# GpSimd issues the gather of the fifth expert ahead in front of each scatter instead of behind it

## The chip, the cores and the metric

The kernel runs on one core of one Trainium2 chip. The metric is the device time of one execution in microseconds; what is reported is the median of several executions. Before the change that median is 1120.4 us, from three executions between 1119.38 and 1122.89 us.

## The reference

What is computed is one decoder layer over 512 tokens of width 1024, in float32. The attention half ends in `x1 = x + merged @ w_out`. The half that this change touches is the mixture of experts behind it: every token goes to 8 of 64 experts, and each expert is a small SwiGLU network of inner width 256.

```python
x1  = x + (sig(gA) * (yA @ w_proj_a) + sig(gB) * (yB @ w_proj_b)) @ w_out
h2  = rmsnorm(x1, g_ffn)
scores  = sigmoid(h2 @ w_router)
top_idx = top_k(scores + router_bias, 8)
top_w   = scores[top_idx] / sum(scores[top_idx]) * 2.5        # the gates
for e in range(64):
    hmid = silu(h2 @ w_gate_e[e]) * (h2 @ w_up_e[e]) * gates[:, e]
    routed += hmid @ w_down_e[e]
out = x1 + shared_swiglu(h2) + routed
```

With 512 tokens, 8 choices and 64 experts, one expert gets 64 tokens on average.

## The kernel before

All queues are written out by hand: each engine has its own program, and semaphores tie them together. After the attention half comes a stage of four items for the shared expert (SH = 4, one for each tile of 128 tokens), and then 64 items, one for each routed expert. "Expert k" below is routed expert k, and "step" is the work of one item on an engine.

For every routed expert:

- TensorE finds its tokens: a product of a one-hot matrix with a table (line 1842) gives token numbers and gates, and VectorE reads them out of PSUM into `idxg` (line 1401) and `gate` (line 1402, which signals `idx_ready`). This is done four experts ahead: the numbers of expert k + 5 come out in the step of expert k + 1.
- GpSimd gathers the rows of these tokens from `hn_dram` in HBM into one of four buffers `xg` (line 596). Numbers that stand for "no token" are out of bounds and move nothing.
- TensorE turns the gathered rows (line 1849), ScalarE and VectorE split them and the weights into a high and a low part (lines 962, 953, 1426, 1433, 903, 1444), and TensorE multiplies gate and up (line 1821), then down (line 1835). The transpose for expert k + 1 stands between gate and up of expert k and down of expert k - 1.
- ScalarE copies the result from PSUM into one of two buffers `y` (line 921). It waits first until the scatter of the expert two before has landed, since that one read the same buffer.
- GpSimd scatters `y` into the output with addition (line 602). A scatter waits until the one before it has landed, because two experts may add to the same row.

The weights, three loads of 1 MB for each expert, are issued by SyncE (line 500) into four buffers.

GpSimd's queue sets the order around the change. It runs strictly in order. First it issues five gathers, for experts 0 to 4. Then `pair(k, u)` is called for k = 0 to 58, with k = 4 to 55 in a hardware loop, and after that the last five scatters. Before each gather and each scatter stands a small instruction of GpSimd's own, `take_turn` (line 592), which waits for the one before it and then signals; it is numbered, and the numbers are the `5 + 2 * k` and `6 + 2 * k` of the change. `gather_k(k, ...)` waits for `xT_psum` (the buffer's former rows have been turned) and `idx_ready` (the token numbers are there). `scatter_k(k, ...)` waits for `y_ready`, `idx_kept` (ScalarE has kept a copy of the token numbers, line 967) and `scattered` (the scatter before has landed).

Of the kernel before, what the change touches and what calls it, by code (L numbers as in the profile page):

```python
# [50 lines left out]
def layer(nc, x, g_mix, w_in, q_norm_a, k_norm_a, q_norm_b, k_norm_b, rel_bias, b_forget, w_gate, b_gate,  # L51
# [98 lines left out]
    with ctx:  # L150
# [194 lines left out]
        def after(eng, s, n):  # L345

            if not isinstance(n, int) or n > 0:
                eng.wait_ge(s, n)
# [209 lines left out]
        @block.gpsimd  # L558
        def _(pool):
            nc.gpsimd.memset(minus_half[:], -0.5).then_inc(pool_set, 1)  # L560
            pool.wait_ge(pool_set, 1)

            def root(dst, src, n, width):

                pool.wait_ge(mean_ready, n)
                nc.gpsimd.tensor_tensor(dst, src, minus_half[:, 0:width], ALU.pow).then_inc(rnorm_ready, 1)  # L566

            n = 0
            for t in range(NT):
                n += 1  # L570
                root(hn_r[:, t:t + 1], hn_ms[:, t:t + 1], n, 1)
            for q in range(B_UNITS):
                if makes_qk(q):
                    n += 1
                    root(rnorm[:, q % 2, :], mean[:, q % 2, :], n, HB)
            for t in range(NT):
                n += 1
                root(hn_r[:, t:t + 1], hn_ms[:, t:t + 1], n, 1)


            pool.wait_ge(hn_stored, 16 * NT)
            for b in range(2):
                pool.wait_ge(tr_ready[b], uses[b])
            for i in range(4):
                nc.gpsimd.memset(xg[i], 0.0).then_inc(pool_set, 1)
            pool.wait_ge(pool_set, 5)
            last_row = pool.to_reg(N - 1)

            def take_turn(before):

                after(pool, turns, before)
                nc.gpsimd.tensor_tensor(turn[:], minus_half[0:16, 0:1], minus_half[0:16, 0:1], ALU.add).then_inc(turns, 1)  # L592

            def gather(slot, before, done):
                take_turn(before)
                pool.indirect_dma_start(out=xg[slot], out_offset=None, in_=hn_dram,  # L596
                                        in_offset=bass.IndirectOffsetOnAxis(idxg[slot][:, 0:1], 0),
                                        bounds_check=last_row, oob_is_err=False).then_inc(done, 16)

            def scatter(slot, idx, before, done):  # L600
                take_turn(before)
                pool.indirect_dma_start(out=out_rows, out_offset=bass.IndirectOffsetOnAxis(idx[:, 0:1], 0),  # L602
                                        in_=y[slot], in_offset=None, bounds_check=last_row, oob_is_err=False,
                                        compute_op=ALU.add).then_inc(done, 16)

            def gather_k(k, slot, before):
                after(pool, xT_psum, k - 3)
                pool.wait_ge(idx_ready, k + 1)
                gather(slot, before, gathered[slot])

            def scatter_k(k, u, before):
                pool.wait_ge(y_ready, 2 * (SH + k + 1))
                pool.wait_ge(idx_kept, k + 1)
                after(pool, scattered, 16 * k)
                scatter(u % 2, idxs[u], before, scattered)

            for k in range(5):
                gather_k(k, k % 4, k)
            for b in based:
                pool.wait_ge(b, 8 * SH)  # L620

            def pair(k, u):
                scatter_k(k, u, 5 + 2 * k)
                gather_k(k + 5, (u + 1) % 4, 6 + 2 * k)

            for k in range(4):
                pair(k, k)
            with pool.Fori(1, (E - 5) // 4) as m:
                for u in range(4):
                    pair(4 * m + u, u)  # L630
            for k in range((E - 5) // 4 * 4, E - 5):
                pair(k, k % 4)
            more = pool.value_load(rounds_i[0:1, 0:1], min_val=0, max_val=ROUNDS - 1)
            for k in range(E - 5, E):
                scatter_k(k, k % 4, 5 + 2 * (E - 5) + k - (E - 5))
            pool.wait_ge(scattered, 16 * E)

            with pool.If(more > 0):
                with pool.Fori(0, more * E) as it:
                    pool.wait_ge(o_idx, it + 1)  # L640
                    gather(0, 2 * E + 2 * it, o_gathered)
                    pool.wait_ge(o_y, it + 1)
                    scatter(0, idxg[0], 2 * E + 2 * it + 1, o_scattered)
                    pool.wait_ge(o_scattered, 16 * it + 16)
            with pool.Else():
                pass
# [1362 lines left out]
```

## Time and profile before

| | |
|---|---|
| median of three executions | 1120.4 us (1119.38 to 1122.89) |
| profiled execution, its own time | 1125.33 us |
| its span in the trace | 1123.3 us |
| TensorE matmul busy | 1089.0 us, 97% |
| VectorE busy | 881.5 us, 78% |
| ScalarE busy | 738.1 us, 66% |
| GpSimd busy | 326.3 us, 29% |
| 64 gathers, line 596 | 103.9 us, 1623 ns each |
| 64 scatters, line 602 | 110.4 us, 1725 ns each |
| 128 turns, line 592 | 101.6 us, 794 ns each |

The profiled execution is one execution with the hardware profiler on; its own time is 4.9 us above the median. The first 440 us or so are the attention half. The routed experts fill the time from about 480 us to the end. In the lower half of the table a duration is that of the instruction on GpSimd, for a gather or a scatter the issue alone: the transfer lands later. The granted TensorE clock is full in nearly the whole span.

### The profile page before, as it was taken

To read this page: it belongs to the slowest core of one execution; us is meant where nothing else is said; L and a number is where in the kernel's file an instruction comes from. 1 tells how busy PE (TensorE), PEld (TensorE's weight loads), DVE (VectorE), ACT (ScalarE), POOL (GpSimd) and SP (SyncE) were. 2 spreads that over 40 slices of the span, in tenths; PEclk is the share of its full clock that TensorE was granted. 3 is DMA by queue.
4 is the path that set the end of the run, shared out by engine and by line. 5 is a ranking of instruction groups with operands and counts; after the bars stand their busy time and mean duration, and the time that the engine had idled before them with its cause. 6 is when DMAs were issued, how large, how long until landed. Compare 5 with 4: busy or idle time off the path is not lost.

```text
span 1123.3 us, 19070 instructions
## 1 busy us (share of the span) xinstructions
PE 1089.0 (97%) x5809; PEld 894.5 (80%) x5809; DVE 881.5 (78%) x1405; ACT 738.1 (66%) x1304; POOL 326.3 (29%) x293
## 2 busy tenths in 40 slices
PE   7999999999999999999999999999999999999995
PEld 6789978777777887478888788888888788888884
DVE  6544385578766835589999999999998999999993
ACT  5434465444446422268888888888888888888883
POOL 1221021000000001126336633333344545534543
PEclk9999999999999999999999999999999999999998
DMA  7243211421522185459999999999999999999962
GB/s 245 77 110 111 81 52 63 150 76 48 159 77 95 62 341 209 171 229 400 374 383 377 376 376 392 381 371 369 375 374 376 380 365 369 375 382 376 376 202 36
DMA packets 69704, 284.69 MB, mean 253 GB/s; under 512 B 16611, under 2 KB 19179, under 8 KB 44700
## 3 DMA queue, kind: packets, MB, share of 16 engines
q1 hardware_dynamic: 51228, 250.50, 57.3%
q0 software_dynamic: 18432, 33.61, 12.8%
q8 instruction: 26, 0.43, 0.2%
q14 instruction: 18, 0.15, 0.0%
HBM read 279.79 MB, written 37.81 MB: 283 GB/s over the span
## 4 chain that ended last, share of the span: by engine, by line
DMA 49%; PE 32%; DVE 7%; issue 5%; POOL 3%; ACT 2%; POOLq 1%; SPq 0%; ACTq 0%; DVEq 0%
DMA out<-arena,idxs 48%; PE bank L1647 21%; PE bank L1795 3%; POOL turn L592 2%; PE bank L1591 2%; PE bank L1809 2%; DVE w_lo L1082 1%; ACT arena L782 1%; DMA arena<-in_w_in 1%; DVE gu_parts L1433 1%; PE bank L1703 1%; PE bank L1716 1%; PE bank L1905 1%; ACT w_hi L681 1%; PE bank L1692 1%
## 5 line engine op out<-in xcount | busy, mean ns | idle before, releaser
L1821 PE MATMUL bank<-gu_parts,xT_parts 128*128 128x512 f32 x1280 | 339.0, 395 | 3.3 <-DVE xT_parts L1426 1.6
L1821 PEld LDWEIGHTS bank<-gu_parts,xT_parts 128*128 128x128 f32 x1280 | 235.3, 188 | 51.0 <-DVE xT_parts L1426 2.7
L1835 PE MATMUL bank<-w_lo 128*128 128x512 f32 x804 | 201.5, 399 | 1.0 <-DVE w_lo L1439 1.0
L592 POOL TENSOR_TENSOR turn<-minus_half 16x1 f32<-16x1 f32 x128 | 101.6, 794 | 345.8 <-DMA out<-arena,idxs 292.7
L1835 PEld LDWEIGHTS bank<-w_lo 128*128 128x128 f32 x804 | 146.3, 188 | 29.7 <-DVE w_lo L1439 1.1
L1647 PE MATMUL bank<-w_hi,hT_hi 128*128 128x512 f32 (+1 forms) x320 | 125.0, 391 | 2.3 <-DVE w_lo L1082 2.3
L1647 PE MATMUL bank<-w_hi,hT_lo 128*128 128x512 f32 (+1 forms) x320 | 122.5, 383 | 0.0
L1647 PE MATMUL bank<-w_lo,hT_hi 128*128 128x512 f32 (+1 forms) x320 | 122.1, 382 | 0.0
L602 POOL DMA_INDIRECT out<-arena,idxs x64 | 110.4, 1725 | 26.7 <-issue 23.8
L1433 DVE TENSOR_TENSOR gu_parts<-arena_x,gu_parts 128x1024 fp32r<-128x1024 f32 x96 | 117.0, 1218 | 1.3 <-ACT gu_parts L953 1.2
L1433 DVE TENSOR_TENSOR gu_parts<-arena,gu_parts 128x1024 fp32r<-128x1024 f32 x96 | 117.0, 1219 | 0.0
L596 POOL DMA_INDIRECT arena<-hn_dram,idxg x64 | 103.9, 1623 | 13.9 <-issue 11.2
L921 ACT ACTIVATE arena<-bank 128x512 f32<-128x512 f32 x128 | 73.2, 598 | 51.3 <-DMA out<-arena,idxs 38.8
L1082 DVE TENSOR_TENSOR w_lo<-arena,w_hi 128x512 fp32r<-128x512 f32 (+1 forms) x112 | 69.1, 668 | 46.5 <-ACT w_hi L681 46.5
L953 ACT ACTIVATE gu_parts<-arena_x 128x1024 fp32r<-128x1024 f32 x96 | 101.9, 1062 | 3.3 <-PE bank L1821 3.3
L953 ACT ACTIVATE gu_parts<-arena 128x1024 fp32r<-128x1024 f32 x96 | 101.9, 1061 | 0.4 <-PE bank L1821 0.2
L1821 PE MATMUL bank<-gu_more,xT_parts 128*128 128x512 f32 x256 | 89.4, 390 | 0.0
L681 ACT ACTIVATE w_hi<-arena 128x512 fp32r<-128x512 f32 (+1 forms) x112 | 61.4, 605 | 28.6 <-PE bank L1647 18.2
L566 POOL TENSOR_TENSOR hn_r<-hn_ms,minus_half 128x1 f32<-128x1 f32 x8 | 4.4, 554 | 250.8 <-DVE hn_ms L1058 250.8
L1444 DVE TENSOR_TENSOR w_lo<-arena,w_lo 128x1024 fp32r<-128x1024 f32 x64 | 75.4, 1219 | 0.9 <-ACT w_lo L903 0.9
L1444 DVE TENSOR_TENSOR w_lo<-arena_x,w_lo 128x1024 fp32r<-128x1024 f32 x64 | 75.4, 1220 | 0.6 <-ACT w_lo L903 0.6
L1849 PEld LDWEIGHTS bank<-cst,arena 128*128 128x128 f32 x512 | 66.6, 192 | 11.4 <-DMA arena<-hn_dram,idxg 4.3
(226 smaller groups left out, 1958.4 us busy)
## 6 DMA issues: line engine op xcount, KB each, us to landing
arena<-in_w_gate_e SPq DMA_DIRECT2D x32, 1024.0 KB, 8.9
arena<-in_w_up_e SPq DMA_DIRECT2D x32, 1024.0 KB, 12.3
arena<-in_w_down_e SPq DMA_DIRECT2D x32, 1024.0 KB, 7.4
arena_x<-in_w_gate_e SPq DMA_DIRECT2D x32, 1024.0 KB, 9.0
arena_x<-in_w_up_e SPq DMA_DIRECT2D x32, 1024.0 KB, 12.2
arena_x<-in_w_down_e SPq DMA_DIRECT2D x32, 1024.0 KB, 7.1
arena<-in_w_in SPq DMA_DIRECT2D x14, 1024.0 KB, 5.4
arena<-in_w_gate SPq DMA_DIRECT2D x8, 1024.0 KB, 5.8
```

What stands on the lines that cost most here:

```text
L592: nc.gpsimd.tensor_tensor(turn[:], minus_half[0:16, 0:1], minus_half[0:16, 0:1], ALU.add).then_inc(turns, 1)
L596: pool.indirect_dma_start(out=xg[slot], out_offset=None, in_=hn_dram, in_offset=bass.IndirectOffsetOnAxis(idxg[slot][:, 0:1], 0), bounds_c ...
L602: pool.indirect_dma_start(out=out_rows, out_offset=bass.IndirectOffsetOnAxis(idx[:, 0:1], 0), in_=y[slot], in_offset=None, bounds_check=la ...
L681: nc.scalar.activation(split_of(w_hi, c, j), raw_of(c, j), ACT.Copy).then_inc(split_hi, 1)
L921: return nc.scalar.activation(y[n][:, h * 512:(h + 1) * 512], psY[h][:], ACT.Copy)
L953: nc.scalar.activation(gu_hi[c].rearrange("p g j c -> p g (j c)"), wgu[slot][:, :, PER * c:PER * (c + 1), :].rearrange("p g j c -> p g (j ...
L1082: nc.vector.tensor_tensor(split_of(w_lo, c, j), raw_of(c, j), split_of(w_hi, c, j).bitcast(f32), ALU.subtract).then_inc(split_lo, 1)
L1433: nc.vector.tensor_tensor(flat(gu_lo[c]), flat(raw_part), flat(gu_hi[c]).bitcast(f32), ALU.subtract).then_inc(gu_lo_ready, 1)
L1444: return nc.vector.tensor_tensor(low[:, :, cols], wd[slot][:, :, cols], high[:, :, cols].bitcast(f32), ALU.subtract)
L1647: last = nc.tensor.matmul(psD[n % 2][:, 0:chunk_cols(c)], left, right, start=(j == 0 and k == 0), stop=(j == ND - 1 and k == 2))
L1821: last = nc.tensor.matmul(out_, a[:, PER * c + j, :], b[c][:, :, j, :], start=(c == 0 and j == 0 and i == 0), stop=(c == CHUNKS - 1 and j ...
L1835: last = nc.tensor.matmul(psY[h][0:rows, :], midT[n][a][:, j, 0:rows], w[b][:, j, h * 512:(h + 1) * 512], start=(j == 0 and k == 0), stop= ...
```

## The change

In `pair`, the gather of expert k + 5 is issued before the scatter of expert k instead of after it. The turn numbers are exchanged with them. Nothing else is changed: the waits of each of the two, the buffers and the number of instructions are the same.

```diff
             def pair(k, u):
-                scatter_k(k, u, 5 + 2 * k)
-                gather_k(k + 5, (u + 1) % 4, 6 + 2 * k)
+                gather_k(k + 5, (u + 1) % 4, 5 + 2 * k)
+                scatter_k(k, u, 6 + 2 * k)
```

On GpSimd the first pairs stand right behind the five gathers. This is the difference there (`-` before, `+` now; `out_0` is the output, and `idxg` and `idxs` carry the number of their buffer, which is the expert's number modulo 4):

```order
 L596 DMA arena<-hn_dram,idxg0 128x1024
-L592 TENSOR_TENSOR turn<-minus_half 16x1 [waits idx_kept,y_ready,turns,based1,based0]
+L592 TENSOR_TENSOR turn<-minus_half 16x1 [waits idx_ready,xT_psum,turns,based1,based0]
+L596 DMA arena<-hn_dram,idxg1 128x1024
+L592 TENSOR_TENSOR turn<-minus_half 16x1 [waits turns,idx_kept,y_ready]
 L602 DMA out_0<-arena,idxs0 512x1024
 L592 TENSOR_TENSOR turn<-minus_half 16x1 [waits turns,idx_ready,xT_psum]
-L596 DMA arena<-hn_dram,idxg1 128x1024
+L596 DMA arena<-hn_dram,idxg2 128x1024
```

The gather of expert 5 (`idxg1`) now stands ahead of scatter 0, and behind scatter 0 comes the gather of expert 6 (`idxg2`).

In the loop, GpSimd had this at the start of a round of four pairs (k a multiple of 4):

```order
L613 REGISTER_ALU [waits y_ready]
L348 REGISTER_ALU [waits idx_kept]
L348 ISA [waits scattered]
L592 TENSOR_TENSOR turn<-minus_half 16x1 [waits turns]
L602 DMA out_0<-arena,idxs0 512x1024
L348 REGISTER_ALU
L608 REGISTER_ALU [waits xT_psum]
L348 REGISTER_ALU [waits idx_ready]
L592 TENSOR_TENSOR turn<-minus_half 16x1 [waits turns]
L596 DMA arena<-hn_dram,idxg1 128x1024
```

And it now has this:

```order
L608 REGISTER_ALU [waits xT_psum]
L348 ISA [waits idx_ready]
L592 TENSOR_TENSOR turn<-minus_half 16x1 [waits turns]
L596 DMA arena<-hn_dram,idxg1 128x1024
L612 ISA
L613 REGISTER_ALU [waits y_ready]
L348 REGISTER_ALU [waits idx_kept]
L348 REGISTER_ALU [waits scattered]
L592 TENSOR_TENSOR turn<-minus_half 16x1 [waits turns]
L602 DMA out_0<-arena,idxs0 512x1024
```

Scatters and gathers alternate as before. What has moved is the pairing: the gather that follows scatter k was that of expert k + 5 and is now that of expert k + 6. The queues of the other engines and of SyncE are unchanged.

## Rows read from the trace of the kernel before

**Rows 1.** The page's chain that ended last, shares of the span by engine.
```profile
DMA 49%; PE 32%; DVE 7%; issue 5%; POOL 3%; ACT 2%; POOLq 1%; SPq 0%; ACTq 0%; DVEq 0%
```

**Rows 2.** Waits from 520 to 1090 us: total us, times, longest us.
```profile
POOL turn L592 <- DMA out<-arena,idxs: 282.2, 59, 8.0
ACT arena L921 <- DMA out<-arena,idxs: 38.8, 37, 2.4
...
PEld bank L1849 <- DMA arena<-hn_dram,idxg: 4.3, 5, 1.3
```

**Rows 3.** Timeline, TensorE's transposes: start us, us, instruction [idle before <-releaser].
```profile
646.01 1.15 PE L1849 MATMUL bank<-cst,arena 128*128 128x128 f32 x8 [1.52 <-DMA arena<-hn_dram,idxg]
...
665.18 1.05 PE L1849 MATMUL bank<-cst,arena 128*128 128x128 f32 x8
674.70 1.05 PE L1849 MATMUL bank<-cst,arena 128*128 128x128 f32 x8
...
1056.38 1.16 PE L1849 MATMUL bank<-cst,arena 128*128 128x128 f32 x8 [0.90 <-DMA arena<-hn_dram,idxg]
...
1094.80 1.05 PE L1849 MATMUL bank<-cst,arena 128*128 128x128 f32 x8
```

**Rows 4.** All 64 gathers (line 596), then all 64 scatters (line 602).
```profile
DMA to landing us min/median/max: 3.1/9.8/14.1
...
DMA to landing us min/median/max: 4.7/8.8/10.7
```

**Rows 5.** Timeline of ScalarE from 1066 to 1084 us, line 921.
```profile
1080.17 1.09 ACT L921 ACTIVATE arena<-bank 128x512 f32<-128x512 f32 x2 [1.67 <-DMA out<-arena,idxs]
```

**Rows 6.** Timeline of GpSimd from 628 to 643 us.
```profile
631.22 5.83 POOL L592 TENSOR_TENSOR turn<-minus_half 16x1 f32<-16x1 f32 x1
...
639.05 0.44 POOL L592 TENSOR_TENSOR turn<-minus_half 16x1 f32<-16x1 f32 x1 [0.82 <-DMA out<-arena,idxs]
```

**Rows 7.** Timeline of VectorE from 628 to 640 us.
```profile
630.57 0.28 DVE L1402 TENSOR_SCALAR gate<-bank 128x1 f32<-128x1 f32 x1
...
631.23 2.36 DVE L1444 TENSOR_TENSOR w_lo<-arena_x,w_lo 128x1024 fp32r<-128x1024 f32 x2
...
636.91 0.47 DVE L1410 SCALAR_TENSOR_TENSOR arena_x<-arena_x,gate,bank 128x256 f32<-128x256 f32 x1
```

**Rows 8.** Timeline of GpSimd from 649 to 679 us.
```profile
651.56 0.58 POOL L592 TENSOR_TENSOR turn<-minus_half 16x1 f32<-16x1 f32 x1
...
669.36 0.59 POOL L592 TENSOR_TENSOR turn<-minus_half 16x1 f32<-16x1 f32 x1
```

**Rows 9.** Timeline of VectorE from 648 to 675 us.
```profile
651.22 0.28 DVE L1402 TENSOR_SCALAR gate<-bank 128x1 f32<-128x1 f32 x1
...
670.29 0.28 DVE L1402 TENSOR_SCALAR gate<-bank 128x1 f32<-128x1 f32 x1
```

**Rows 10.** Timeline of GpSimd from 596 to 612 us.
```profile
601.46 7.08 POOL L596 DMA_INDIRECT arena<-hn_dram,idxg  x1 [0.24 <-issue]
```

**Rows 11.** Chain of waits: start us, us, what; a scatter from issue to landing.
```profile
505.99 9.32 DMA out<-arena,idxs
...
599.56 9.27 DMA out<-arena,idxs
...
610.29 9.25 DMA out<-arena,idxs
```

**Rows 12.** Timeline of VectorE from 486 to 508 us, line 1402.
```profile
487.79 0.28 DVE L1402 TENSOR_SCALAR gate<-bank 128x1 f32<-128x1 f32 x1
...
506.10 0.28 DVE L1402 TENSOR_SCALAR gate<-bank 128x1 f32<-128x1 f32 x1
```

**Rows 13.** Timeline of GpSimd from 488 to 522 us.
```profile
488.15 0.42 POOL L592 TENSOR_TENSOR turn<-minus_half 16x1 f32<-16x1 f32 x1 [14.10 <-DVE gate L1402]
...
515.92 5.84 POOL L592 TENSOR_TENSOR turn<-minus_half 16x1 f32<-16x1 f32 x1 [2.15 <-DMA out<-arena,idxs]
521.92 1.60 POOL L602 DMA_INDIRECT out<-arena,idxs  x1 [0.16 <-POOL turn L592]
```

## Prediction

> **What bounds the kernel now.** I read the chain of waits first. DMA holds 49% of the span [rows 1], and the page's next line gives 48% to the scatters; in the expert stage the chain goes from scatter to scatter, each issued when the one before has landed. A scatter lands 8.8 us after its issue in the median [rows 4], and the scatter at 599.56 us, landed at 608.83, is followed by the next at 610.29 [rows 11]. That is 1.46 us from landing to issue, at other places somewhat less, so one expert costs this chain between 9.5 and 10.3 us.
>
> TensorE comes second. Its transposes mark one step each: 9.52 us between two undisturbed ones (665.18 and 674.70), but 448.79 / 46 = 9.76 us on average between 646.01 and 1094.80 [rows 3]. So it loses 0.24 us in each step, 11 us in these 46. The list of waits names two causes. ScalarE waits for scatters to land before it may overwrite a result buffer (38.8 us in 37 times), and passes on what exceeds its slack. And TensorE's weight loads wait for gathered rows, 4.3 us in 5 times [rows 2]. The first is the scatter chain's brake: GpSimd spends 282.2 us, 59 times, waiting for scatters to land [rows 2], so results have long been ready and the landing decides.
>
> Last come the timelines of GpSimd and VectorE, for what makes a gather late. A turn at 631.22 us takes 5.83 us, until 637.05. VectorE runs from 631.23 to 636.91 without a break, lines 1444 and 1433, and the turn ends when line 1410 begins [rows 6, 7]. The gather behind that turn is the one for which TensorE waits 1.52 us at 646.01 [rows 3]. Where the turn starts early enough it is harmless: at 651.56 it takes 0.58 us [rows 8].
>
> **The change part by part.** No instruction, byte or semaphore is added or removed, and scatters and gathers still alternate on GpSimd. Every gather moves one place ahead, that is one step of 9.5 us.
>
> *Gathers come earlier.* The 5 waits for gathered rows (1.52 us the longest shown, 0.90 us the last) vanish: a step of lead is more than the longest delay seen, 7.08 us for a gather's issue [rows 10] or 5.83 us for a turn. The bounds are -4.3 us [rows 2] and 0. What is late next is the scatter chain, and its times do not depend on when rows arrive. When TensorE no longer stops for a gather it soon runs into the ScalarE copy that waits for a landing. Even after the last gather wait at 1056.38 the copy at 1080.17 still waits 1.67 us for a scatter [rows 3, 5]. So the first four waits are worth 0, and of the last I take half of its 0.90 us: -0.45 us.
>
> *The start of the pairs.* Scatter 0 now stands behind the gather of expert 5, whose token numbers are ready at 506.10 + 0.28 = 506.38 us [rows 12]. A turn that waits for such a signal starts 0.08 us after it (488.07 to 488.15) [rows 12, 13]. So: turn at 506.46, 0.6 us; gather from 507.3, 1.6 us in the mean of the page; and the scatter's turn at about 509 falls into VectorE's run, which begins 0.38 us after the gate signal and lasts 5.7 us [rows 7], to 512.44. Scatter 0 goes out at 512.6 instead of 505.99 and lands 9.32 us later [rows 11], at 521.9. That is 6.6 us later than before. But scatter 1 was itself held: its turn took 5.84 us from 515.92, and it was issued at 521.92 [rows 13]. Now its turn starts at 522.0 and it is issued at 522.6: +0.7 us on the chain. Bounds: 0, if scatter 0 is not held, because scatter 1 then is held as before (no gain is possible, as scatter 0 can't land earlier than it did); and +2.3 us, if scatter 0 takes the longest time of all scatters, 10.7 us [rows 4]. I take +0.7.
>
> The Trainium skill ("SBUF — State Buffer", section "SBUF: two separate sides") says that VectorE and GpSimd share one port pair as an exclusive lock, held for the whole instruction by whoever starts first. The trace agrees on the lock, but here GpSimd is kept out over five VectorE instructions, 5.83 us, not one. By the rule alone scatter 0 would wait some 1.2 us, scatter 1 would not move, and the sum would be 0.7 us lower.
>
> *In the loop.* The gather behind scatter k is now that of expert k + 6, and its token numbers come one step later than those of k + 5. For the turn at 651.56 nothing changes: the gate signal that it now needs came at 651.50 [rows 8, 9]. The turn at 669.36 would wait for 670.29 + 0.28 = 670.57, 1.3 us longer [rows 8, 9]. I count 18 of the 55 gathers in mid-stage that started so early. GpSimd's queue behind this wait holds the next scatter only, and that waits for a landing that comes 8.8 us (the median) after the issue at 668.30 anyway, so on GpSimd the cost is 0. What stays uncertain is the transfer: the gather's packets reach the queues later, with a scatter in flight ahead and one behind. The nearest rows are a gather held for 7.08 us [rows 10]: the scatter ahead of it took 9.27 us and the next 9.25 us [rows 11], 0.45 us each over the median. That is 0.9 us for a delay of 5.5 us, or 0.2 us for 1.3 us; 18 times 0.2 is 3.8 us. The sign could be the other, since the scatter ahead then has the engines to itself for longer. Bounds -3.8 and +3.8 us. I take 0: ordinary late gathers (1.6 us into the step, like that behind 651.56) belong to the majority in the median of 8.8 us.
>
> *The end.* The last five scatters follow each other in both kernels, at the pace of TensorE's results: 0.
>
> **Sum.** -0.45 + 0.7 + 0 + 0 = +0.25 us on 1125.33 us, the profiled execution, which is 1123.3 us of span and 2.0 us around it. The median of the runs shown is 4.9 us below this execution. I carry the difference over: 1120.4 + 0.25 = 1120.65, said as 1120.6 us. All lower bounds together give -8.1 us (1112.3), all upper ones +6.1 us (1126.5).
>
> **The rivals.**
>
> *The gather waits were real time (faster).* If TensorE's stops for rows add to the scatter brake instead of being covered by it, the whole 4.3 us comes back: 1116.1 us. If late gathers also relieve the scatters ahead, up to 3.8 us more: 1112.3. For it: a TensorE stop of 1.52 us is visible in the timeline, and behind it lies the step of 9.52 us, with seven more like it by my count, so the stage is not held by scatters everywhere. Against it: the 37 waits of ScalarE for landings are spread over the whole stage, and 4.3 us of stops explain less than half of the 11 us lost.
>
> *The gather in front keeps the scatter waiting (slower).* Place: a gather's turn that meets VectorE's run. It decides from 0.37 us behind the gate signal: the turn at 631.22 started 0.37 us after 630.85 and was held [rows 6, 7]; a woken turn is expected at 0.08 us, a margin of 0.29 us. If the waking takes longer inside the loop, the turn ends 6.2 us after the signal, the gather is issued until 7.3 us, and a scatter whose predecessor landed sooner loses 1 us or so. In the held case of before it lost nothing (the next scatter's turn came at 639.05, 0.82 us after the gather's issue was over) [rows 6]. If 10 scatters lose 1 us each: +10, 1131 us. A milder form of the same sign is the start and the packets at their upper bounds: +2.3 + 3.8, 1126.5 us. For it: four gathers of before were held in mid-stage. Against it: the turn at 651.56 started 0.06 us after its signal and took only 0.58 us.
>
> *The change does nothing.* The order of transfers in the queues stays scatter, gather, scatter; only the gather's expert changes. This is within the forecast.
>
> **How the numbers follow.** A measurement of this kernel can tell about 0.3%, or 3.4 us, from no change. The forecast, the scatter chain as the limit, has 0.57; it would come out between 1117 and 1124. The faster rival has 0.25, and around half a chance to reach below 1115.5. The slower one has 0.18 in both its forms, most of it in the milder. That gives faster 0.25, same 0.57, slower 0.18. The range that leaves out about 0.2 is 1115 to 1125; the forecast's own is 1118.5 to 1123.
>
> **What would show it.** In the new profile the waits of line 1849 for gathered rows are gone. The first two scatters are issued near 512.6 and 522.6 us. No gather's turn starts before its gate signal, and each lies within 0.1 us of it or behind a scatter. ScalarE's wait for landings stays near 39 us or grows by what TensorE no longer loses, and the average step stays near 9.76 us. It is wrong if the average step falls below 9.70 us (the gather waits were real, or scatters land sooner), or if turns of more than 5 us become more than the five or six of before and landing-to-issue grows (the slower rival).

## The result: 5.4 us slower

| | before | changed |
|---|---|---|
| median of 22 executions each | 1121.05 us (1116.65 to 1125.85) | 1127.04 us (1120.30 to 1132.97) |
| ratio, with its 95% interval | | 1.0048 [1.0033, 1.0063] |
| profiled execution, its own time | 1125.33 us | 1128.57 us |
| its span | 1123.3 us | 1126.5 us |

The two medians lie 6.0 us apart; the ratio with its interval puts the changed kernel 0.48% slower, 5.4 us of 1121.05, and 5.4 is the size used below. The forecast was 1120.6 us with a range of 1115 to 1125, and 1127.04 lies above it. It came out as the slower rival said, nearest in size to its milder form (1126.5).

The page of the changed kernel has this line of busy times, and this chain that ended last by engine. The chain answers to [rows 1].

```profile
PE 1092.0 (97%) x5809; PEld 897.0 (80%) x5809; DVE 881.0 (78%) x1405; ACT 739.4 (66%) x1304; POOL 390.4 (35%) x293
...
PE 51%; DMA 21%; DVE 11%; issue 9%; ACT 3%; POOL 2%; POOLq 0%; DVEq 0%; ACTq 0%; SPq 0%
```

GpSimd is busy for 390.4 us instead of 326.3. DMA's share of the chain fell from 49% to 21%, and TensorE's and VectorE's rose. The groups of GpSimd say which instructions grew (line, engine, operation, names, shapes, count, then busy us and mean ns of one, then idle us before them by releaser):

```profile
L592 POOL TENSOR_TENSOR turn<-minus_half 16x1 f32<-16x1 f32 x128 | 154.7, 1209 | 286.4 <-DMA out<-arena,idxs 201.7 <-DVE gate L1402 62.6 <-issue 10.8
L602 POOL DMA_INDIRECT out<-arena,idxs x64 | 113.0, 1766 | 24.8 <-issue 22.8 <-POOL turn L592 2.0
L596 POOL DMA_INDIRECT arena<-hn_dram,idxg x64 | 94.8, 1481 | 14.5 <-issue 10.8 <-POOL turn L592 0.9
```

The turns grew from 101.6 to 154.7 us (794 to 1209 ns each). In the timeline 17 turns take more than 5 us, where 6 did before. The waits from 520 to 1090 us answer to [rows 2] (total us, times, longest us):

```profile
POOL turn L592 <- DMA out<-arena,idxs: 194.7, 48, 7.1
ACT arena L921 <- DMA out<-arena,idxs: 36.4, 24, 3.3
...
POOL turn L592 <- DVE gate L1402: 17.7, 17, 2.6
...
PEld bank L1829 <- DVE arena_x L1410: 7.3, 9, 1.9
```

No wait of line 1849 for gathered rows is left, so this part of the change did what it should. ScalarE waits less often for a landing, but longer: 1.5 us each (36.4 / 24) instead of 1.0 (38.8 / 37). In total it waits 36.4 us, and 40.6 when the changed kernel was profiled again; with the order of before it is 38.8 us, and 34.6, 31.0 and 21.3 in three controls below. And 17 turns now wait for the gate signal.

The last line shows where TensorE loses time: its weight loads of line 1829, which bring in the product of gate and up to be turned, wait for line 1410 of VectorE, which makes that product. Before, the same line of the view was this:

```profile
PEld bank L1829 <- DVE arena_x L1410: 2.7, 5, 1.0
```

It is 6.2 us in 9 times when the changed kernel was profiled again, and 2.7, 1.6 and 1.3 us in the three controls. So the stops for gathered rows have gone and stops behind VectorE have come in their place.

**Where the time goes in one step.** This is the timeline of the changed kernel from 699 to 724 us, GpSimd, the VectorE instructions that matter, and lines 921 and 903 of ScalarE (start us, us, instruction, in brackets the idle time before it and what ended it):

```profile
699.56 1.59 POOL L602 DMA_INDIRECT out<-arena,idxs  x1 [0.51 <-issue]
...
700.37 2.01 ACT L903 ACTIVATE w_lo<-arena_x 128x1024 fp32r<-128x1024 f32 x2
...
701.11 0.21 DVE L1401 TENSOR_SCALAR idxg<-bank 128x1 uint32<-128x1 f32 x1
701.24 0.28 DVE L1402 TENSOR_SCALAR gate<-bank 128x1 f32<-128x1 f32 x1
701.43 0.55 DVE L1398 TENSOR_TENSOR arena_x<-iota_b,arena 128x384 bf16<-128x384 bf16 x1
701.69 6.01 POOL L592 TENSOR_TENSOR turn<-minus_half 16x1 f32<-16x1 f32 x1 [0.54 <-DVE gate L1402]
701.90 2.36 DVE L1444 TENSOR_TENSOR w_lo<-arena_x,w_lo 128x1024 fp32r<-128x1024 f32 x2
...
707.57 0.48 DVE L1410 SCALAR_TENSOR_TENSOR arena_x<-arena_x,gate,bank 128x256 f32<-128x256 f32 x1
707.85 1.04 POOL L596 DMA_INDIRECT arena<-hn_dram,idxg  x1
708.29 0.60 ACT L921 ACTIVATE arena<-bank 128x512 f32<-128x512 f32 x1
708.93 1.24 POOL L592 TENSOR_TENSOR turn<-minus_half 16x1 f32<-16x1 f32 x1
...
710.32 1.59 POOL L602 DMA_INDIRECT out<-arena,idxs  x1 [0.16 <-issue]
...
720.06 1.09 ACT L921 ACTIVATE arena<-bank 128x512 f32<-128x512 f32 x2 [2.27 <-DMA out<-arena,idxs]
720.12 0.18 POOL L592 TENSOR_TENSOR turn<-minus_half 16x1 f32<-16x1 f32 x1 [5.74 <-DMA out<-arena,idxs]
720.81 1.59 POOL L602 DMA_INDIRECT out<-arena,idxs  x1 [0.51 <-issue]
...
721.24 2.02 ACT L903 ACTIVATE w_lo<-arena 128x1024 fp32r<-128x1024 f32 x2
...
722.27 0.33 POOL L592 TENSOR_TENSOR turn<-minus_half 16x1 f32<-16x1 f32 x1
722.47 2.36 DVE L1444 TENSOR_TENSOR w_lo<-arena,w_lo 128x1024 fp32r<-128x1024 f32 x2
722.91 1.69 POOL L596 DMA_INDIRECT arena<-hn_dram,idxg  x1 [0.31 <-issue]
```

The gather's turn starts at 701.69 and ends at 707.70, after line 1410 has begun. Its gather goes out at 707.85, 6.74 us behind the start of line 1401. By its arrival records the scatter of 699.56 had landed at 708.19. The next scatter's turn does not start 0.16 us later, as a turn that waited for a landing does (719.96 to 720.12), but when the gather's issue is over, at 708.93. There it meets VectorE's next instruction, takes 1.24 us, and the scatter is issued at 710.32: 2.13 us behind the landing. It lands at 719.96, and ScalarE's copy of line 921, which waits for it, is 2.27 us late. At 722.27 a turn in the same place against VectorE (its L1401 starts at 721.68, 0.59 us ahead, against 0.58 at 701.69) takes only 0.33 us.

What differs between these two turns is ScalarE. VectorE's first instruction of line 1444 needs the result of the first of the two of line 903. By the records that one ended at 701.43 in the held case, 0.47 us before line 1444 began. In the other it ended at 722.31, after the turn had started, and line 1444 began 0.16 us behind it: VectorE was still waiting. The same divides nearly all such turns, as the last section shows.

**Counts over the whole stage**, from the arrival and issue records of the traces. "Excess" adds up, over the 58 gaps from a landing to the next scatter's issue, what each has beyond 0.86 us, the gap of an undisturbed one.

| kernel | turns over 5 us | gaps over 1.6 us | excess us | T0 to T20 us | T20 to T63 us |
|---|---|---|---|---|---|
| before | 6 | 4 | 13.8 | 196.1 | 420.1 |
| changed | 17 | 13 | 19.8 | 198.2 | 421.1 |
| changed, profiled again | 18 | 11 | 20.1 | 196.9 | 420.1 |
| order of before, three controls below | 4, 6, 4 | 3, 4, 4 | 12.6, 12.3, 11.1 | 193.4, 194.7, 195.1 | 420.2, 418.5, 417.1 |

Of the 13 long gaps of the changed kernel 11 stand in a step with a held turn, and of the 11 when it was profiled again 10 do. Leaving out the gap in front of scatter 1, which is long in every one of these traces, the 16 steps with a held turn have 13.2 us of excess, 0.8 us each. Before, where the held instruction stood behind the scatter, six such steps had 1.1 us together.

T0, T20 and T63 are the transposes (line 1849) of the first, the 21st and the last expert; the last one stands at 1097.90 us in the changed kernel and at 1094.80 before [rows 3]. The four traces with the order of before average 194.8 and 419.0 us, the two of the changed kernel 197.6 and 420.6: 2.7 us lost in the first 20 steps, 1.6 us in the other 43. That is 4.3 of the 5.4 us. Single executions scatter by a microsecond or two (T0 to T20 alone from 193.4 to 196.1 us with the order of before), so the split is rough. The scatter's own flight is not longer: 8.71 us on average over the first 58 in the changed kernel, 8.66 when profiled again, 8.82 before.

### The profile page after: what moved, and what is told of

Same layout as the page of the kernel before. It is cut to its first block, busy times and chain, and to the rows that moved or that the text cites. A ratio compares the mean times of both kernels' runs of the same rounds, so it can differ in the third digit from the quotient of the medians.

```text
span 1126.5 us, 19070 instructions
## 1 busy us (share of the span) xinstructions
PE 1092.0 (97%) x5809; PEld 897.0 (80%) x5809; DVE 881.0 (78%) x1405; ACT 739.4 (66%) x1304; POOL 390.4 (35%) x293
## 3 DMA queue, kind: packets, MB, share of 16 engines
q0 software_dynamic: 18432, 33.61, 12.6%
## 4 chain that ended last, share of the span: by engine, by line
PE 51%; DMA 21%; DVE 11%; issue 9%; ACT 3%; POOL 2%; POOLq 0%; DVEq 0%; ACTq 0%; SPq 0%
PE bank L1647 21%; DMA out<-arena,idxs 20%; PE bank L1821 12%; PE bank L1835 5%; PE bank L1795 3%; PE bank L1591 2%; DVE gu_parts L1433 2%; PE bank L1809 2%; PE bank L1849 2%; DVE w_lo L1082 1%; POOL turn L592 1%; DVE xT_parts L1426 1%; ACT arena L782 1%; DVE w_lo L1444 1%; DMA arena<-in_w_in 1%
## 5 line engine op out<-in xcount | busy, mean ns | idle before, releaser
L1821 PEld LDWEIGHTS bank<-gu_parts,xT_parts 128*128 128x128 f32 x1280 | 235.8, 188 | 51.1 <-DVE xT_parts L1426 1.8
L592 POOL TENSOR_TENSOR turn<-minus_half 16x1 f32<-16x1 f32 x128 | 154.7, 1209 | 286.4 <-DMA out<-arena,idxs 201.7
L1835 PEld LDWEIGHTS bank<-w_lo 128*128 128x128 f32 x804 | 146.3, 188 | 29.7 <-DVE w_lo L1439 1.1
L602 POOL DMA_INDIRECT out<-arena,idxs x64 | 113.0, 1766 | 24.8 <-issue 22.8
L921 ACT ACTIVATE arena<-bank 128x512 f32<-128x512 f32 x128 | 73.2, 600 | 50.7 <-DMA out<-arena,idxs 36.4
L596 POOL DMA_INDIRECT arena<-hn_dram,idxg x64 | 94.8, 1481 | 14.5 <-issue 10.8
L566 POOL TENSOR_TENSOR rnorm<-mean,minus_half 128x8 f32<-128x8 f32 x20 | 32.7, 1637 | 146.5 <-DVE mean L1157 146.5
## 6 DMA issues: line engine op xcount, KB each, us to landing
arena<-in_w_up_e SPq DMA_DIRECT2D x32, 1024.0 KB, 12.3
```

The source lines that it names most:

```text
L921: return nc.scalar.activation(y[n][:, h * 512:(h + 1) * 512], psY[h][:], ACT.Copy)
L1821: last = nc.tensor.matmul(out_, a[:, PER * c + j, :], b[c][:, :, j, :], start=(c == 0 and j == 0 and i == 0), stop=(c == CHUNKS - 1 and j ...
L1835: last = nc.tensor.matmul(psY[h][0:rows, :], midT[n][a][:, j, 0:rows], w[b][:, j, h * 512:(h + 1) * 512], start=(j == 0 and k == 0), stop= ...
```

## The experiments

Theory A: the change sets the gather's turn next to VectorE's run; the turn is caught, its gather becomes late, and as it stands in front of a scatter the scatter is late too. Rivals: the start alone (B), later packets that lengthen the scatters' flight (C), and others named with the runs. All were timed in five rounds beside the kernel before, whose median was 1121.3 to 1121.9 us in these sessions.

| run | median us | ratio to before, 95% |
|---|---|---|
| e1_start_only | 1122.96 | 0.9998 [0.9978, 1.0018] |
| e2_rest_only | 1124.96 | 1.0017 [0.9998, 1.0035] |
| e10_changed_again | 1126.92 | 1.0036 [1.0019, 1.0054] |
| e4_early_idx_after | 1126.12 | 1.0033 [1.0013, 1.0054] |
| e6_early_idx_before | 1122.05 | 0.9998 [0.9981, 1.0015] |
| e7_onehot_first_after | 1128.35 | 1.0058 [1.0035, 1.0081] |
| e8_onehot_first_before | 1121.88 | 1.0006 [0.9984, 1.0027] |
| e9_one_turn_before | 1117.58 | 0.9952 [0.9929, 0.9976] |
| e14_one_turn_again | 1119.05 | 0.9973 [0.9958, 0.9988] |
| e11_all_late_after | 1172.71 | 1.0454 [1.0419, 1.0489] |
| e17_all_late_before | 1120.99 | 0.9999 [0.9986, 1.0012] |
| e15_no_gather_turn | 1123.77 | 0.9994 [0.9964, 1.0023] |
| e16_no_turns | 1119.35 | 0.9980 [0.9961, 1.0000] |

### The two halves of the change

```diff
             def pair(k, u):
+                if isinstance(k, int) and k < 4:            # e1; e2 has the opposite condition
+                    gather_k(k + 5, (u + 1) % 4, 5 + 2 * k)
+                    scatter_k(k, u, 6 + 2 * k)
+                else:
                     scatter_k(k, u, 5 + 2 * k)
                     gather_k(k + 5, (u + 1) % 4, 6 + 2 * k)
```

> Only the first four pairs (k = 0 to 3) have the gather in front; the loop and the last pairs are as before. Theory A (held turns in the loop: a gather's turn that wakes on the gate signal loses the race for the port against VectorE's run and keeps the scatter behind it waiting): within 2 us of the kernel before, since the 17 turns over 5 us of the changed kernel fall back to 6 or 7. Theory B (the start: scatter 0 behind the gather of expert 5, scatter 1 issued 2.4 us late, step 7 of TensorE 3.7 us late, carried to the end): +4 to +6 us, most of the loss of the changed kernel. Theory C (transfers: the gathers' packets reach the queues later everywhere): within 1 us.

> The first four pairs are as before, all others (k = 4 to 58) have the gather in front. Theory A: +4 to +7 us, the whole loss of the changed kernel, with 12 or more turns over 5 us. Theory B: within 2 us of the kernel before. Theory C: +4 to +6 us, however many turns are held.

The first half alone gives 0.9998 [0.9978, 1.0018], which excludes the 4 to 6 us that B gives to the start. The second half alone is 1.0017 [0.9998, 1.0035], on the slower side, but the upper end, 3.9 us, lies below the 4 to 7 us that A expected of it; it has 11 turns over 5 us, where A said 12 or more. Their medians are 1.3 and 3.3 us above the 1121.65 us of the kernel before in that session. The traces point the same way: e1 has 8 turns over 5 us and 8.5 us of excess, e2 has 21.3 us of excess, as much as the whole change. So the larger part seems to sit in the steady stage, but neither half can by itself be told from no change for certain. That their ratios come to 1.0015 together and the whole to 1.0036 or 1.0048 can be the noise of these intervals; whether the halves add up stays open.

> The changed kernel again, beside the others on this chip: +4 to +7 us against the kernel before by all theories. The trace tells whether the late step 7 of TensorE (13.3 us instead of 9.5) and the 17 held turns come back (Theory A: 12 or more held turns; Theory B: a step of over 12 us at the start), or whether either was an accident of one execution.

The changed kernel is slower again, 1.0036. Its first profile had one step of 13.3 us near the start (transposes at 538.46 and 551.75 us). The second has none over 12 us there, and is slower all the same. So that step is not the cause.

### Moving VectorE's work against the turn

```diff
-                low_midT_i(SH + k, u % 2, SLOTS)
                 if ix:
                     dve.wait_ge(mid_ready, SH + k + 1)
                     dve.wait_ge(idx_kept, k + 1)
                     idx_k(k + 4, u)
+                low_midT_i(SH + k, u % 2, SLOTS)
```

This sets lines 1401 and 1402 ahead of line 1439, in the changed order (e4) and, as a control, in that of before (e6).

> The changed kernel with one edit on VectorE: the token numbers and gates (lines 1401, 1402) are read ahead of the low part of the turned result (line 1439) instead of behind it. So line 1439 and the one-hot (line 1398) stand between the gate signal and VectorE's run of line 1444, and the woken turn has 0.6 us of margin instead of 0.2. Theory A: nearly no gather's turn is held (under 5 over 5 us), and the time falls by 4 us or more, to that of the kernel before or up to 3 us below it, since the gather waits are gone too. Theory B and C: stays 4 to 7 us slower than the kernel before, as the order on GpSimd and in the queues is that of the changed kernel.

> The kernel before with the same edit on VectorE and the old order on GpSimd, as a control. Theory A: 0 to 3 us faster than the kernel before, by the few turns and gathers that were held in it; Theories B and C: within 1 us of it. If it is much faster (over 4 us), the edit itself does something else, and the result of the run on the changed kernel has to be read against this one.

The control is at 0.9998, the changed order at 1.0033. But A's count was missed: 20 turns over 5 us in e4, not fewer than 5. The timeline of GpSimd in e4 has many like these:

```profile
755.76 6.28 POOL L592 TENSOR_TENSOR turn<-minus_half 16x1 f32<-16x1 f32 x1 [0.28 <-DVE gate L1402]
...
785.00 6.28 POOL L592 TENSOR_TENSOR turn<-minus_half 16x1 f32<-16x1 f32 x1 [0.53 <-DVE gate L1402]
```

Nothing is won for the turn, since VectorE's run does not begin with line 1444, as I had taken it, but with the one-hot of line 1398 ahead of it; the turn now meets that and is held 6.28 us. Where VectorE had to wait for ScalarE in between, the turn slips in:

```profile
707.04 0.36 DVE L1439 TENSOR_TENSOR w_lo<-bank,w_lo 128x192 fp32r<-128x192 f32 x1
707.20 0.18 POOL L592 TENSOR_TENSOR turn<-minus_half 16x1 f32<-16x1 f32 x1 [0.22 <-DVE gate L1402]
707.32 0.55 DVE L1398 TENSOR_TENSOR arena<-iota_b,arena 128x384 bf16<-128x384 bf16 x1
```

Line 1439 reads PSUM; lines 1398, 1444 and 1433 have both inputs in SBUF. The Trainium skill ("SBUF — State Buffer", section "SBUF: two separate sides") names a VectorE instruction with two SBUF inputs as one that takes the pair it shares with GpSimd. By that rule these three and only these hold the turn, and the trace agrees. As before, it does not agree on the length of the hold: 6.28 us cover several instructions in a row, not one.

The next pair sets the one-hot ahead of the numbers (e7 changed order, e8 that of before):

```diff
+                if oh:
+                    onehot_k(k + 5, (u + 1) % 2)
                 if ix:
                     dve.wait_ge(mid_ready, SH + k + 1)
                     dve.wait_ge(idx_kept, k + 1)
                     idx_k(k + 4, u)
-                if oh:
-                    onehot_k(k + 5, (u + 1) % 2)
```

> The changed kernel, with VectorE's one-hot (line 1398) moved ahead of the reading of the token numbers and gates. Line 1444 now follows the gate signal at once, so a gather's turn that wakes on this signal should nearly always be held until VectorE's run ends. Theory A (a held gather turn keeps the next scatter waiting): over 30 turns of more than 5 us instead of 17, and 3 to 15 us slower than the changed kernel, so +8 to +20 us against the kernel before. Theory B (the loss sits in the start, where scatters 0 and 1 go out late): as the changed kernel within 2 us, +4 to +7 us. Theory C (later packets of the gathers disturb the scatters): slower too, but the scatters take longer from issue to landing, rather than being issued later after a landing.

> Control: the same move of the one-hot on VectorE, with the old order on GpSimd. A gather's turn doesn't wake on the gate signal here. All theories: within 2 us of the kernel before, with fewer than 10 turns over 5 us. If it is slower by as much as the run on the changed kernel, the move itself costs, and that run says nothing.

The control is again at no change (1.0006), the changed order at 1.0058, the slowest of those with unchanged waits. It has 20 turns over 5 us, where A said over 30, and 49 between 0.9 and 5 us, mostly of 1.00 us. ScalarE's wait for landings is 51.1 us from 520 to 1090, against 31.0 in the control. The excess of its gaps is only 12.7 us, against 12.3 in e8. So in e7 the loss is not explained by the gaps; I have no account of it.

What the two pairs do show: with either order of VectorE's work, the changed order of GpSimd is slower by 0.35% and 0.52%, and with the gather behind the scatter neither order matters. Neither pair took the held turns away, so these runs do not test the hold itself.

### Late gathers on purpose

```diff
                 pool.wait_ge(idx_ready, k + 1)
+                if not isinstance(k, int) or k > 4:
+                    pool.wait_ge(mid_ready, k + 2)
                 gather(slot, before, gathered[slot])
```

The added wait is met when VectorE has finished line 1410 behind its run, where a held turn ends too. e11 has it in the changed order, e17 in the order of before.

> The changed order, and every gather from expert 5 on also waits until VectorE has finished line 1410 of the step (mid_ready, k + 2). So no gather's turn meets VectorE's run any more, but each of the 59 is issued some 7.3 us behind the start of line 1401, as the held ones are (6.75 us), in front of its scatter. Theory A (what costs is a late gather in front of a scatter: the scatter's turn starts when the gather's issue is over and not when the scatter before has landed; 13 such steps cost about 6 us in the changed kernel): no gather turn over 5 us, the sum from landing to next issue grows from 69.5 us to over 90 us, time 1130 to 1145 us, ratio 1.008 to 1.02. Theory P (what costs is the hold itself, two engines disturbing each other at the shared port): with the held turns gone the time falls back to that of the kernel before, 1120 to 1123 us.

> The order of before, with the same extra wait that gave 1172.71 us in the changed order: every gather from expert 5 on waits until VectorE has finished line 1410 of its step. Theory A (a late gather costs because it stands in front of its scatter): behind the scatter it is covered by the scatter's flight of 8.8 us, so 1119 to 1125 us, ratio 0.998 to 1.003, sum from landing to next issue at most as before (63.6 us). Theory R (the rows come too late, or the added wait itself costs, wherever the gather stands): most of the 51 us show here as well, 1150 us or more, with TensorE waiting for gathered rows.

This is the clearest result: 1172.71 us in front of the scatter, 1120.99 us behind it, with the same wait in the same gathers. In e11 the turns are no longer held (3 over 5 us), so a gather can be late and costly here without any hold. (In both kernels the lines behind the two added ones carry numbers higher by 2.) The waits of e11 from 520 to 1090 us:

```profile
POOL turn L592 <- DVE arena_x L1412: 313.8, 53, 6.4
ACT arena L923 <- DMA out<-arena,idxs: 66.9, 26, 9.2
DVE w_lo L1441 <- ACT w_lo L920: 58.8, 24, 8.6
```

and its GpSimd from 665 to 669 us:

```profile
665.29 0.18 POOL L592 TENSOR_TENSOR turn<-minus_half 16x1 f32<-16x1 f32 x1 [6.29 <-DVE arena_x L1412]
665.94 1.04 POOL L596 DMA_INDIRECT arena<-hn_dram,idxg  x1 [0.46 <-ACT arena L923]
667.01 0.23 POOL L592 TENSOR_TENSOR turn<-minus_half 16x1 f32<-16x1 f32 x1
667.40 1.59 POOL L602 DMA_INDIRECT out<-arena,idxs  x1 [0.16 <-issue]
```

The scatter goes out 2.11 us behind the end of the gather's wait (667.40 - 665.29), however long ago its predecessor landed. The excess of the gaps is 97.1 us (34 gaps over 1.6 us). Theory A had expected 1130 to 1145 us; the time is far above that. The added wait also closes a loop: late scatter, late copy of line 921, late line 1410, late gather. 51 us over 59 gathers is 0.86 us for each.

In e17 the gather goes out at the same point of VectorE's step and costs nothing. The two engines around 703 us, line 1412 of VectorE being what line 1410 is in the others:

```profile
702.62 0.47 DVE L1412 SCALAR_TENSOR_TENSOR arena_x<-arena_x,gate,bank 128x256 f32<-128x256 f32 x1
...
703.03 0.18 POOL L592 TENSOR_TENSOR turn<-minus_half 16x1 f32<-16x1 f32 x1 [5.85 <-DMA out<-arena,idxs]
703.73 1.59 POOL L602 DMA_INDIRECT out<-arena,idxs  x1 [0.52 <-issue]
704.80 0.59 POOL L592 TENSOR_TENSOR turn<-minus_half 16x1 f32<-16x1 f32 x1
705.63 1.04 POOL L596 DMA_INDIRECT arena<-hn_dram,idxg  x1 [0.24 <-issue]
```

The gather's own issue is over at 706.67, 6.36 us before the next scatter's turn starts at 713.03, on a landing. In the order of before the gather comes this late at nearly every step of its own accord, so the wait is hardly ever the last one, and the slack behind the scatter covers it.

Together the two runs show that the place in front of the scatter is what makes a late gather cost. They do not show that the held turns are all of the 5.4 us: no run kept the gather in front and took only the hold away. For that there is the count by steps above.

### The gather without a turn of its own

In the order of before, the gather of a pair goes straight behind its scatter, and the scatter's turn waits for both (e9, repeated as e14):

```diff
             def pair(k, u):
-                scatter_k(k, u, 5 + 2 * k)
-                gather_k(k + 5, (u + 1) % 4, 6 + 2 * k)
+                gather_waits(k + 5)                  # xT_psum and idx_ready, as in gather_k
+                scatter_k(k, u, 5 + k)
+                pool.indirect_dma_start(out=xg[(u + 1) % 4], ...)
```

The inserted gather stands at line 629 in the views below.

> The kernel before, where the gather of a pair has no turn of its own: the scatter's turn waits for both, and the gather is issued right behind the scatter. Turns can no longer be held between scatter and gather, and GpSimd issues the gather 0.8 us earlier. Theory A: the six held turns and the waits of TensorE for rows go; 1 to 5 us faster than the kernel before. Rival (the scatter chain alone counts, and neither a turn nor a late gather costs it anything): within 1 us.

> The kernel before without the gather's own turn, once more, for its size and as the partner of the two above on the same chip. It was 0.9952 [0.9929, 0.9976] of the kernel before, 1117.58 us. Theory A: 0.993 to 0.998 again, no turn over 5 us. If the first result was chance: 0.999 to 1.001.

0.9952 and 0.9973, both intervals below 1: faster than the kernel before by 5.4 and 3.0 us, and than the changed one by 9.5 and 8.0 us in medians. GpSimd in e9:

```profile
663.70 0.18 POOL L592 TENSOR_TENSOR turn<-minus_half 16x1 f32<-16x1 f32 x1 [6.03 <-DMA out<-arena,idxs]
664.04 1.59 POOL L602 DMA_INDIRECT out<-arena,idxs  x1 [0.16 <-issue]
665.94 1.05 POOL L629 DMA_INDIRECT arena<-hn_dram,idxg  x1 [0.31 <-issue]
```

From turn to scatter it is now 0.34 us, where it is 0.69 in the changed kernel (720.12 to 720.81), and the chain of that kernel shows GpSimd's register instructions of lines 348 and 608 between the two, which e9 has ahead of the turn. No turn is over 5 us in e9, one in e14. The 58 gaps add up to 37.3 and 29.7 us, against 63.6 before, and the excess falls to 6.2 and 1.7 us. TensorE's waits for gathered rows are gone as well in both. How much of the gain is theirs and how much is the shorter way from landing to issue, these runs do not separate.

The same in the changed order (e15): the gather stands in front of its scatter without a turn, behind a no-operation that carries its wait.

```diff
             def pair(k, u):
-                gather_k(k + 5, (u + 1) % 4, 5 + 2 * k)
-                scatter_k(k, u, 6 + 2 * k)
+                gather_waits(k + 5)
+                pool.nop(nofuse=True)
+                pool.indirect_dma_start(out=xg[(u + 1) % 4], ...)
+                scatter_k(k, u, 5 + k)
```

> The changed order, but the gather of a pair has no turn of its own; it is issued behind a no-operation of GpSimd that carries its wait, as soon as the token numbers are there. The scatter's turn behind it stays. Theory A (the gather's turn, caught by VectorE's run, is the whole cost of the change): the gathers go out 0.2 to 0.3 us behind the gate signal, sum from landing to next issue 30 to 50 us, time 1116 to 1121 us, ratio 0.994 to 0.999, as the kernel before without the gather's turn (1117.58 and 1119.05 us). Theory H (the issue instruction of the gather is caught as the turn was, since it begins at the same place): many gather issues of 7 us, time 1122 to 1128 us, and more, now that a late gather in front of a scatter is seen to cost 0.87 us (1172.71 us with all 59 late). Theory C (the order alone costs): 1122 to 1124 us with no long instruction on GpSimd.

Its ratio is 0.9994 [0.9964, 1.0023], its median 1123.77 us: no faster than the kernel before. By the medians it loses what e9 wins, though its interval overlaps those of e9 and e14. Its group of the gathers on GpSimd, and one of those concerned (line 1410 is here what line 1402 is in the changed kernel):

```profile
L629 POOL DMA_INDIRECT arena<-hn_dram,idxg x59 | 155.7, 2639 | 74.9 <-DVE gate L1410 42.3 <-ACT idxs L975 20.9 <-issue 11.6
...
651.03 6.29 POOL L629 DMA_INDIRECT arena<-hn_dram,idxg  x1 [1.98 <-ACT idxs L975]
657.36 0.18 POOL L592 TENSOR_TENSOR turn<-minus_half 16x1 f32<-16x1 f32 x1
```

The mean gather takes 2639 ns to issue, 1237 ns in e9, and 13 instructions of issue take over 5 us. Theory H holds as far as the mechanism goes: the issue instruction is caught where the turn was. Where its microseconds go is not shown, though: the profiled execution took 1120.21 us, 3.6 below the median, and its gaps sum to 39.7 us, hardly more than the 37.3 of e9. C, the order costing with no long instruction at all, was not met in a pure form, and a part of it can't be excluded.

e16 leaves out the scatter's turn as well, in the order of before:

```diff
+                pool.nop(nofuse=True)
-                scatter_k(k, u, 5 + 2 * k)
+                pool.indirect_dma_start(out=out_rows, ...)      # behind the waits of scatter_k
```

> The order of before, and neither gather nor scatter of the 59 pairs has a turn; each is issued behind a no-operation of GpSimd that carries its wait. Against the kernel before without the gather's turn (1117.58 and 1119.05 us, sum from landing to next issue 37 and 30 us) this takes a turn of 0.2 to 0.4 us and a hand-over of 0.2 us out of the way from a landing to the next scatter's issue. Theory A with the scatter chain as the limit: sum of 15 to 20 us, time 1111 to 1117 us, ratio 0.990 to 0.996. Theory T (TensorE is the limit once the turns are no longer held): as with one turn, 1117 to 1119 us. If the issue instructions themselves are held instead (7 us each): 1120 to 1125 us.

0.9980 [0.9961, 1.0000]. It is not faster than e9 or e14. The path from landing to issue did not shorten (mean gap 0.85 us, against 0.64 in e9), and 6 issue instructions are over 5 us. The scatter's turn is not a term worth removing.

## Why the prediction was wrong

- *What bounds the kernel* (the scatter chain, with ScalarE as its messenger): held in part. Where landing-to-issue was lengthened or shortened most, the time went the same way (e11, e9, e14). It is not the only term: e7, e15 and e16 are slower than their gaps say.
- *Gathers come earlier, worth -0.45 us*: the waits of line 1849 did vanish, and in the changed kernel the losses are larger than what they may have given back. The faster rival did not come true. That the waits were worth next to nothing is not shown: e9 and e14, which have lost them too, are faster.
- *The start, +0.7 us with bounds 0 and 2.3*: mis-sized. Scatter 0's turn was not held until VectorE's run was over, and scatter 0 went out at 509.30, not 512.6. But scatter 1, which I let go 0.6 us behind the landing, has the gather of expert 6 in front of it, and that one's turn was caught. GpSimd in the changed kernel, answering to [rows 13]:

```profile
508.88 0.27 POOL L592 TENSOR_TENSOR turn<-minus_half 16x1 f32<-16x1 f32 x1
509.30 2.42 POOL L602 DMA_INDIRECT out<-arena,idxs  x1 [0.16 <-POOL turn L592]
516.08 5.67 POOL L592 TENSOR_TENSOR turn<-minus_half 16x1 f32<-16x1 f32 x1 [4.36 <-issue]
521.89 1.05 POOL L596 DMA_INDIRECT arena<-hn_dram,idxg  x1
522.98 1.22 POOL L592 TENSOR_TENSOR turn<-minus_half 16x1 f32<-16x1 f32 x1
524.36 1.60 POOL L602 DMA_INDIRECT out<-arena,idxs  x1 [0.16 <-POOL turn L592]
```

  Scatter 1 goes out at 524.36, 2.4 us later than before [rows 13], just over the upper bound. In e1, which has the gathers in front here too and scatter 1 at 524.51, the time is 0.9998 of before, so a late scatter 1 need not reach the end.
- *In the loop, cost on GpSimd 0*: this is the step that failed. It rests on "that waits for a landing that comes 8.8 us (the median) after the issue at 668.30 anyway, so on GpSimd the cost is 0". The gather's wait does lie in the shadow of the flight, but only if the turn behind the gate signal is short. From one row ahead of the loop, I put the woken turn at 0.08 us behind the signal. In the loop it is 0.18 us: in the stretch above the gate's instruction ends at 701.52 and the turn starts at 701.69 (0.17). The margin of 0.29 us that I gave it was counted to line 1444, and VectorE's run begins with line 1398, here at 701.43, ahead of the turn itself. So the margin was no measure: of the 38 turns that start 0.58 to 0.60 us behind the start of line 1401, 28 take 0.32 to 0.52 us and ten take 6.01. The start does not decide between them; whether VectorE's next instruction was still waiting for ScalarE does (last section). The runs showed in place of 0 a late next scatter: 0.8 us for each held turn in front of it.
- *The slower rival*: its mechanism is the one that e11 and e17 show, and its price, "10 scatters losing 1 us each", is near what is seen: behind the start, ten steps with a held turn have a gap over 1.6 us, 0.9 to 1.6 us over the undisturbed gap each. The time lost is less than 10 us; one reason may be that a scatter that starts late does not always make the next copy late. Its chance was too low, above all because the evidence against it, the turn at 651.56 [rows 8], was a single row of a place with two outcomes. In that step VectorE was still waiting for ScalarE: line 903 ended at 651.72, after the turn's start, and line 1444 began at 651.88. At 631.22 it had ended 0.39 us before line 1444.
- *Bound of the packets, 3.8 us either way*: no sign of it. The mean flight moved by -0.1 us.
- *The test I named, turns of more than 5 us*: this was the right one (17 instead of 6). "No gather's turn starts before its gate signal" came true and was harmless as a test, as both theories gave it.

## What to carry to other kernels

In a queue that runs in order, put what may be late behind what others wait for, not in front of it: the same late gather cost 51 us in front of the scatter and nothing behind it. A place that is reached "when the signal comes" is a place beside whatever the signalling engine does next; look in the trace at which of its instructions starts within half a microsecond of the signal, and count how often a neighbour placed there is caught, rather than read one instance. An instruction that exists only to pass a turn on can be worth removing where it stands next to such a run: without the gather's turn the kernel of before is 5.4 and 3.0 us faster. Without the scatter's too it gained nothing more.

## What the runs showed of the hardware

- A GpSimd instruction on 16 elements that starts 0.58 to 0.60 us behind line 1401, 0.26 us into the one-hot of line 1398 in both stretches shown, has two outcomes: about 0.33 us, or 6.01 us. I had expected the start to decide. It is the input of the next VectorE instruction, line 1444, that divides them. In all ten held cases ScalarE's line 903, which makes this input, had ended 0.47 to 1.17 us before line 1444 began; in 26 of the 28 short ones line 1444 began 0.15 to 0.16 us behind that end, so VectorE had been waiting for it. (The other two have 1.18 and 1.20 us.) Profiled again, the changed kernel divides without an exception: 13 held at 0.46 to 1.17 us, 25 short at 0.15 to 0.16. So the turn slips in where VectorE's next instruction is not yet released. This was read from the records; no run set out to move it.
- The hold spans what VectorE does back to back with both inputs in SBUF: one-hot, two of line 1444, three of line 1433, up to 6.28 us, and ends when line 1410, which reads PSUM, begins. The Trainium skill ("SBUF — State Buffer", section "SBUF: two separate sides") gives the pair to whoever starts first for the whole instruction. By that alone the turn of 701.69 would have had the pair when the one-hot ended at 701.98, and not at the end of the run; here the measurement decides.
- The issue instruction of an indirect DMA can be caught in the same way (13 times in e15, over 5 us each), not only arithmetic.
